# Retention outputs copied out of PSUM by halves, scaled in SBUF, and turned between two heads of the next chunk

**Trace summary.** How to read it: one execution, slowest core, us unless ns; L and a number is a source line. 1 busy time by engine, 2 the same in 40 slices (tenths; PEclk the granted TensorE clock), 3 DMA queues, 4 the chain that set the end, 5 groups by cost and what they waited for, 6 DMA issues and landing times. The chain is left out here.

```text
span 2786.4 us, 44753 instructions
## 1 busy us (share of the span) xinstructions
PE 2702.5 (97%) x17355; PEld 2277.9 (82%) x17355; DVE 2107.3 (76%) x3262; ACT 1287.9 (46%) x2296; POOL 343.9 (12%) x273
## 2 busy tenths in 40 slices
PE   9999988989999999999999999899999999999998
PEld 7888877888888888888878887788877888888886
DVE  6644445775799999898889885366658999998978
ACT  5323345853454444443356754566543544444332
POOL 0000056340000000000000001365511000000001
PEclk9999999999999999999999999999999999999999
DMA  5323252534322222284322433532042122224652
GB/s 184 121 106 116 81 178 94 151 99 161 119 79 91 83 91 76 107 327 144 107 102 106 152 93 124 175 124 93 18 167 108 63 84 81 91 78 177 238 189 90
DMA packets 162444, 339.08 MB, mean 122 GB/s; under 512 B 35584, under 2 KB 69568, under 8 KB 151616
## 3 DMA queue, kind: packets, MB, share of 16 engines
q1 hardware_dynamic: 143664, 321.54, 32.6%
q10 hardware_dynamic: 18576, 14.75, 1.7%
HBM read 252.17 MB, written 84.05 MB: 121 GB/s over the span
## 5 line engine op out<-in xcount | busy, mean ns | idle before, releaser
L2494 POOL TENSOR_TENSOR ffn_down_rstd<-ffn_down_rstd,ffn_down_power 128x1 f32<-128x1 f32 x15 | 15.0, 1000 | 1263.2 <-DVE ffn_down_rstd L2430 1263.2
L1051 DVE TENSOR_TENSOR even_in_w_lo<-even_in_raw_left,even_in_w_hi 128x512 fp32r<-128x512 f32 x80 | 49.9, 686 | 88.2 <-ACT even_in_w_hi L976 88.2
L934 PE MATMUL even_in_acc<-even_in_w_hi,even_x_hi 128*128 128x512 f32 x256 | 99.6, 389 | 0.0
L935 PE MATMUL even_in_acc<-even_in_w_lo,even_x_hi 128*128 128x512 f32 x256 | 99.6, 389 | 0.0
L936 PE MATMUL even_in_acc<-even_in_w_hi,even_x_lo 128*128 128x512 f32 x256 | 99.6, 389 | 0.0
L4024 DVE SCALAR_TENSOR_TENSOR even_mixed<-even_mixed,odd_qkv_taps 128x1023 f32<-128x1023 f32 (+2 forms) x72 | 92.1, 1281 | 4.9 <-ACT even_mixed L3857 3.2
L3508 DVE CUSTOM_DVE_ANT_0 dil_probs<-dil_bank,dil_mask 128x128 f32<-128x128 f32 (+1 forms) x192 | 56.0, 347 | 38.9 <-PE dil_bank L3417 32.2
L936 PE MATMUL even_in_acc<-even_in_w_hi,even_in_s_lo 128*128 128x512 f32 x192 | 74.7, 389 | 0.0
L934 PE MATMUL even_in_acc<-even_in_w_hi,even_in_s_hi 128*128 128x512 f32 x192 | 74.7, 389 | 0.0
L935 PE MATMUL even_in_acc<-even_in_w_lo,even_in_s_hi 128*128 128x512 f32 x192 | 74.7, 389 | 0.0
L3464 ACT ACTIVATE dil_probs<-dil_probs,dil_neg_peak 128x128 f32<-128x128 f32 (+1 forms) x192 | 70.7, 442 | 2.6 <-DVE dil_neg_peak L3513 2.6
(11 more groups left out here) (881 smaller groups left out, 9221.1 us busy)
## 6 DMA issues: line engine op xcount, KB each, us to landing
ffn_w_raw<-in_ffn_up SPq DMA_DIRECT2D x42, 1024.0 KB, 4.8
even_mixed<-in_ffn_down SPq DMA_DIRECT2D x28, 512.0 KB, 4.1
odd_mixed<-in_ffn_down SPq DMA_DIRECT2D x28, 512.0 KB, 4.0
hp<-even_in_stage SPq DMA_DIRECT2D x13, 1024.0 KB, 4.2
hidden<-even_mixed SPq DMA_DIRECT2D x22, 512.0 KB, 2.6
ffn_w_raw<-in_od_w_qkv SPq DMA_DIRECT2D x11, 1024.0 KB, 5.7
hidden<-odd_mixed SPq DMA_DIRECT2D x22, 512.0 KB, 2.6
even_in_raw_left<-in_ev_w_in SPq DMA_DIRECT2D x10, 1024.0 KB, 5.0
```

The costliest lines, as they stand in the source:

```text
L934: pe.matmul(to, hi[:, tok], wh, start=(opens and k == 0), stop=False, skip_group_check=not opens)
L935: pe.matmul(to, hi[:, tok], wl, start=False, stop=False, skip_group_check=not opens)
L1051: dve.tensor_tensor(w_lo[:, p % 2, k], source(i)[:, k], f32(w_hi[:, p % 2, k]), ALU.subtract).then_inc(lo_ready, 1)
```

**Starting point.**

- time, median of 3: 2781.31 us (2777.66 to 2781.51)
- span of the profiled execution: 2786.4 us
- PE busy: 2702.5 us (97%)
- DVE busy: 2107.3 us (76%)
- ACT busy: 1287.9 us (46%)
- POOL busy: 343.9 us (12%)
- 396 to 408 us, of 12.00: PE, DVE, ACT, POOL busy: 11.47, 7.82, 7.30, 11.17 us
- 420 to 432 us, of 12.00: PE, DVE, ACT, POOL busy: 11.44, 8.13, 6.93, 11.17 us
- 432 to 444 us, of 12.00: PE, DVE, ACT, POOL busy: 9.16, 6.91, 5.36, 10.51 us

**Computes.**

```python
def _rms(xf):
    return xf * lax.rsqrt(jnp.mean(xf * xf, -1, keepdims=True) + EPS)

def _retention(q, k, v):
    ...
    scores = jnp.einsum('bhnid,bhnjd->bhnij', qc, kc) * dmat[None, :, None]
    o_intra = jnp.einsum('bhnij,bhnje->bhnie', scores, vc)
    kv = jnp.einsum('bhnjd,bhnje->bhnde', kc * zeta[None, :, None, :, None], vc)

    def step(r_state, kv_n):
        return r_state * g_chunk[None, :, None, None] + kv_n, r_state
    ...
    o_inter = jnp.einsum('bhnid,bhnde->bhnie', qc, r_prev) * xi[None, :, None, :, None]
    return (o_intra + o_inter).reshape(b, h, s, dv)

def _even_mixer(x, positions, w_in, w_out):
    ...
    ya = _rms(_retention(qa, ka, _heads(va, RET_HEADS).astype(F32)))
    ya = (_merge(ya) * jax.nn.silu(ga.astype(F32))).astype(x.dtype)
    ...
```

**Patch.** Once a chunk's `o_ps` is complete, VectorE copies it into y, raw, in two halves of two heads (`keep`); the half of heads 0 and 1 waits until ScalarE has squared those, and ScalarE's squares of heads 2 and 3 wait until the other half has been copied. The scaling works on y in place. TensorE's next `o_ps` waits for both copies and the squares instead of y, and the turn of the previous y moves from ahead of the dilated keys' turn to a place between heads 1 and 2 of the new `o_ps`. On ScalarE the copy of the dilated keys and the copy of the turned y change places; the load of q and k is issued behind both, as before.

```diff
--- before.py
+++ after.py
@@ -2950,7 +2950,7 @@
         masked = sc.sem("masked")
         kv_done = sc.sem("kv_done")
         state_ready = sc.sem("state_ready")
-        o_done = sc.sem("o_done")
+        o_done, o_kept = sc.sem("o_done"), sc.sem("o_kept")
         squared = sc.sem("squared")
         gate_ready = sc.sem("gate_ready")
         rstd_step = sc.sem("rstd_step")
@@ -2989,6 +2989,7 @@
             dve.sem_inc(rot_done, 2)
             dve.sem_inc(masked, 1)
             dve.sem_inc(y_done, 8)
+            dve.sem_inc(o_kept, 2)
             dve.memset(state[:, 0].rearrange("p h e -> p (h e)"), 0.0).then_inc(state_ready, 4)
             dve.memset(power[:], -0.5).then_inc(power_set, 1)
             dve.memset(eps[:], EPS).then_inc(power_set, 1)
@@ -3009,15 +3010,24 @@
                 dve.tensor_tensor(rot[s][:, :, 0:ROT_A], prod[:, 0], prod[:, 2], ALU.subtract).then_inc(rot_done, 1)
                 dve.tensor_tensor(rot[s][:, :, ROT_A:RET_DK], prod[:, 1], prod[:, 3], ALU.add).then_inc(rot_done, 1)
 
+            def keep(n):
+                dve.wait_ge(o_done, 1 + n + 1)
+                dve.wait_ge(y_turned, 1 + n)
+                dve.tensor_copy(y[:, H // 2:H], o_ps[:, H // 2:H]).then_inc(o_kept, 1)
+                dve.wait_ge(squared, 4 + 4 * n + H // 2)
+                dve.tensor_copy(y[:, 0:H // 2], o_ps[:, 0:H // 2]).then_inc(o_kept, 1)
+
             def output(n, s):
                 dve.wait_ge(rstd_step, 2 * n + 2)
                 dve.wait_ge(gate_ready, 1 + n + 1)
-                dve.wait_ge(y_turned, 1 + n)
+                dve.wait_ge(o_kept, 2 + 2 * n + 2)
                 for h in range(H):
-                    dve.scalar_tensor_tensor(out=y[:, h], in0=o_ps[:, h], scalar=rstd[:, s, h:h + 1],
+                    dve.scalar_tensor_tensor(out=y[:, h], in0=y[:, h], scalar=rstd[:, s, h:h + 1],
                                              in1=gate[:, s, h], op0=ALU.mult, op1=ALU.mult).then_inc(y_done, 1)
 
             def body(n, s, prev, one, two):
+                if prev:
+                    keep(n - 1)
                 if one and prev:
                     cosines(n + 1, 1 - s)
                 if prev:
@@ -3140,14 +3150,15 @@
                 for c in range(NBH // 4):
                     mm = pe.transpose(t_ps[:, 2 * H + c], small[:, s, c * P:(c + 1) * P], ident[:])
                 mm.then_inc(dq_turned, 1)
-                if prev:
-                    output(n - 1)
                 pe.wait_ge(masked, 1 + n + 1)
                 for c in range(NBH // 4):
                     mm = pe.transpose(s_ps[:, c], small[:, s, (NBH // 4 + c) * P:(NBH // 4 + c + 1) * P], ident[:])
                 mm.then_inc(dk_turned, 1)
-                pe.wait_ge(y_done, 8 + 4 * n)
+                pe.wait_ge(o_kept, 2 + 2 * n)
+                pe.wait_ge(squared, 4 + 4 * n)
                 for h in range(H):
+                    if prev and h == H // 2:
+                        output(n - 1)
                     v = vg[:, s, h * RET_DV:(h + 1) * RET_DV]
                     pe.matmul(o_ps[:, h], feat[:, 2 * H + h], state[:, s, h], start=True, stop=False)
                     mm = pe.matmul(o_ps[:, h], scores[:, h], v, start=False, stop=True)
@@ -3176,10 +3187,10 @@
                                ACT.Silu).then_inc(gate_ready, 1)
                 act.wait_ge(dq_turned, n + 1)
                 act.mul(dil_q[:, :, ds(n * P, P)], t_ps[:, 2 * H:3 * H], DIL_HD ** -0.5).then_inc(dq_copied, 1)
+                act.wait_ge(dk_turned, n + 1)
+                act.copy(dil_k[:, :, ds(n * P, P)], s_ps).then_inc(dk_copied, 1)
                 if prev:
                     output(n - 1)
-                act.wait_ge(dk_turned, n + 1)
-                act.copy(dil_k[:, :, ds(n * P, P)], s_ps).then_inc(dk_copied, 1)
                 if two:
                     act.wait_ge(cos_done, 2 * n + 2)
                     act.wait_ge(sin_done, 2 * n + 2)
@@ -3193,6 +3204,8 @@
                     return
                 act.wait_ge(squared, 4 + 4 * n)
                 for h in range(H):
+                    if h == H // 2:
+                        act.wait_ge(o_kept, 2 + 2 * n + 1)
                     act.activation(squares[:, h], o_ps[:, h], ACT.Square, scale=RET_DV ** -0.5,
                                    accum_out=sumsq[:, s, h:h + 1]).then_inc(squared, 1)
```

**Forecast.** TensorE was taken to work through nearly all of each some 10 us retention chunk, its waits ended by load and y. 1.3 + 0.68 - 0.3, about 1.7 us, in five chunks made 8.5 us: 2790 us, 8 in 10 between 2781 and 2800.

**After the run.** Run time went up by 1.5%.

| | before | after |
|---|---|---|
| time, median of 4 | 2781.41 us (2777.66 to 2781.69) | 2820.99 us (2818.49 to 2829.21) |
| ratio to before, 95% interval | | 1.0147 (1.0134 to 1.0161) |
| span of the profiled execution | 2786.4 us | 2827.4 us |
| TensorE busy | 2702.5 us | 2716.9 us |
| VectorE busy | 2107.3 us | 2131.7 us |

The change makes the kernel 39.6 us slower by the medians; 2790 us was forecast. Most of the 41 us between the two profiled spans arises in retention: the first operation of the dilated stage starts at 460.5 us before and at 496.5 us after.

What follows compares the result with a forecast made beforehand.

Steps and rivals of the forecast that it cites:

- The load is issued later and lands on the path: ScalarE in retention: the load of q and k, issued behind y's copy, moves about 1.3 us later; the cosines already wait for it.
- The scaling 0.3 us sooner from SBUF: VectorE in retention: the four output operations, reading SBUF instead of the banks, may end some 0.3 us sooner, an estimate.
- The mask instead of y, 0.68 us more: TensorE in retention: it waits for the mask instead of y; the mask stands behind the output on VectorE and takes 0.68 us.
- The clock, "some us more": TensorE in retention: a longer idle may lower its clock, which could add some us more, outside the 8.5 us sum.
- Five chunks at 1.7 us: Retention: about 1.7 us more per chunk in the five whose load is issued behind a turn of y, 8.5 us.
- The copies are free: VectorE in retention: the two copies out of the banks fall into its idle 3.87 us before the cosines and cost nothing.
- The other side: Retention: load early enough, copies free TensorE of 0.4 to 2.7 us before y's turn per chunk, 2776 us; over 0.2% faster 0.08.

**Why the prediction was wrong: the direction held, the size did not.**

**The main cause of the outcome.** The change takes 39.6 us by two causes, each isolated by itself. The new order without the copies (y's turn between the heads, and the next load of q and k issued behind y's copy) made the kernel 0.94% slower (1.0077 to 1.0111); with the load issued ahead of y's copy, and so somewhat earlier than in the kernel before, the same order cost nothing (1.0, 0.9985 to 1.0015). The copies with the scaling in SBUF, in the old order, made it 0.55% slower (1.0038 to 1.0073), because the scaling of y then reads both its tensors from SBUF and so gets in GpSimd's way; the same copies with the scaling left on the banks cost nothing (0.9999, 0.9989 to 1.0009). TensorE's halved clock is a follow-up of either and is contained in both figures. Together they make 1.49%, where the change has 1.47%; that this fits so well is in part luck, for the causes do not fall singly: in the changed kernel the load's move gave back only 0.36%. Which cause is the larger is not settled either: in the profiled executions retention became 18.5 us longer by the order alone and 20.5 us by the scaling alone.

**The steps that failed.** The prediction summed, per chunk, 1.3 us for the later load, 0.68 us for the wait for the mask and -0.3 us for the scaling from SBUF: 1.7 us, in five chunks. In a steady chunk the measured 6.8 us are 1.4 us for the load, 0.6 us for the mask, 1.6 us for the scaling, 1.1 us for a second cosine product that slowed down, and 2.1 us for TensorE's clock. So the load and the mask were sized well. The scaling had the wrong sign, the second product was not seen, and the clock was named but put into the sum at nothing.

**The load is issued later and lands on the path: right.** The prediction put the issue of the load 1.3 us later against the squares of the same chunk. It went from 3.08 us ahead of them to 1.37 us in a steady chunk, 1.7 us later, and the cosine products started 1.43 us later.

**The second cosine product: missed.** Before, VectorE's cosine products and GpSimd's sine products of the same rotation were staggered in most chunks. A later load releases both at the same moment, at 433.92 and 433.96 us. The second product, two SBUF inputs, then takes 1.75 us instead of 0.69 and ends 0.55 us after GpSimd's 1.77 us operation does: 1.08 us more per chunk. The kernel before shows it already, in the two intervals that were the longest behind the first, where the product took 1.77 and 1.76 us. The prediction could have priced it by these rows of the kernel before (its timelines of 405 to 409 and of 438 to 441 us):

```profile
406.21 1.48 POOL L3054 TENSOR_TENSOR ret_first_prod<-ret_first_qk,even_rot_sin 128x512 f32<-128x512 f32 x1
406.47 1.77 DVE L3002 TENSOR_TENSOR ret_first_prod<-ret_first_qk,even_rot_cos 128x512 f32<-128x512 f32 x1
```

```profile
439.19 1.76 DVE L3002 TENSOR_TENSOR ret_first_prod<-ret_first_qk,even_rot_cos 128x512 f32<-128x512 f32 x1
```

**The scaling 0.3 us sooner from SBUF: wrong, and with the wrong sign.** This is the one step whose reasoning was wrong. Four scalings took 3.25 us in the changed kernel instead of 1.65, and 3.98 us with the load or the order put back. Even undisturbed there was nothing to gain: the shortest scaling took 0.47 us from SBUF and from the banks alike. The estimate did not ask who else reads SBUF in that stretch; in two stretches of 12 us GpSimd was busy for 11.2 us before the change. The Trainium skill has the rule, in "SBUF — State Buffer", section "Who interferes with whom": a VectorE instruction with two SBUF inputs contends with a GpSimd instruction that reads SBUF, and one with at most one SBUF input, outside the two-port modes, does not. The traces agree: with one input in the banks the mean of 28 scalings was 475 ns, with both in SBUF 1038 ns, in two kernels that differ in nothing else. And where no GpSimd operation ran, two scalings with both inputs in SBUF took 0.87 us together.

**The mask instead of y, 0.68 us more: right, about 0.6 us.** TensorE's wait now ends with the mask, which VectorE makes behind the scaling. From the mask's start to the next squares the steady chunk took 5.15 us before. With the order changed, the load early and the scaling on the banks it took 5.76 us (0.74 to the turn of the dilated keys, 5.02 behind it), with the clock up in both. That kernel still took the time of before, because its load came earlier than before and shortened the two chunks that had waited longest for it. With the load ahead and the scaling in SBUF the new order cost 0.56% more than the copies in the old order (1.0111 against 1.0055). There TensorE waited 3.9 us for the mask and an interval took 14.9 to 16.3 us, where the old order took 14.3 to 15.6. How much of that is the order of the work and how much the clock was not separated.

**The clock, "some us more": right in kind, but left out of the sum.** The stretch from the dilated keys' turn to the next squares took 7.1 us in a steady chunk, of which 2.1 is the clock; the granted clock was 0.50 in the first 4.2 us of it. Over the six intervals between squares that makes about 12.5 us, an estimate by the 5.02 us that the stretch takes at full clock. With the idle time filled by transposes the kernel took 2809.12 us instead of 2820.99, and the granted clock over most of retention was 0.95 instead of 0.83.

**Five chunks at 1.7 us: the number was right, the size was not.** Behind the five loads that wait for a turn of y the intervals between squares grew by 5.9 to 7.0 us four times and by 2.8 us once, 29.6 us in all. The last had been long before (14.1 us), so it gave some back, as the prediction said. Outside the sum the last chunk, which has no load to wait for, grew by 4.0 us: there only the scaling, the mask and the clock act.

**The copies are free: right.** They fall into VectorE's idle time ahead of the cosine products, and the kernel with them and the scaling on the banks took 2782.37 against 2783.03 us.

**The other side.** The gain foreseen as the strongest counter case, TensorE freed of its wait for y, did not come. Even without the late load and the slow scaling the new order gave no gain that could be measured. The mask stands behind the same scaling on VectorE, so TensorE waits 1.24 us for it where it had waited 0.38 us for y.

**What to carry to other kernels.**

Moving an operand from PSUM to SBUF beside a busy GpSimd is not a speed-up: count the SBUF inputs of each VectorE operation that overlaps GpSimd's, and price it by a row of the same trace in which such an operation did overlap one. Before an operation is moved within an engine's program, look at what is issued behind it: a load that sits behind it in the queue moves too, and where the profile shows a wait for that load, the shift comes back as the length of the chunk. And a new idle stretch on TensorE is priced with the work behind it at half clock, not with the wait alone.

**What the runs showed of the hardware that was not expected.**

- The same `scalar_tensor_tensor` of 128x256, with one input in PSUM, took 473 to 475 ns on average and 484 ns at most, though GpSimd was busy for most of that time; with both inputs in SBUF the shortest took 472 ns, the mean was 904 ns in the changed kernel and 1038 ns where it met more of GpSimd's work, the longest 1497 ns. With no GpSimd operation beside them, two in a row took 0.87 us. GpSimd pays too: two of its 128x128 products went from 0.87 to 1.22 us.
- The granted clock of TensorE mostly fell behind a wait of 2.5 to 6.0 us, sometimes at once and sometimes within the next microsecond. Behind the wait of 5.36 us the next four turns took 1.11 us instead of 0.60, while y's turn, begun 4.3 us later, was at full speed again (1.04 us). Not every such wait did it: in the kernel with the new order alone a wait of 3.52 us left the clock up (the granted clock was 1.00 behind it) and that interval took 13.1 us, while the later ones took 15.1 to 16.5 us. Forty transposes of 4.53 us in all, with 1.31 us of idle time left behind them, kept it up (0.65 us); with 3.57 us left they did not (1.12 us).
- Two costs that add when each is measured alone (0.94% and 0.55%, 1.47% together) need not fall singly: the load's move gave 0.94% back where the scaling was fast, and 0.36% where it was slow. In the latter VectorE, with its cosine products done early, waited 1.01 us for GpSimd's `rstd`.
